# A Mamba mixer's scan rewritten with tokens on partitions and interleaved with the projections of the neighbouring stretches

## What was changed

The scan, gate and group norm now keep tokens on partitions; z and the convolved x are produced in that layout by exchanging the two operands of their products, and only the normed y is transposed, in bf16. The diagonals of the convolution are made on the host and loaded from HBM. The pre-norm of the mixer and the three conditioning products move into phase 1, and the normed input goes through HBM. In phase 2 a slot is 16 steps of the scan of one half (8 for each chunk); after each step come tiles of the next half's projections and of the previous half's output projection. A slot -1 has only projections. Weights come in pieces of 512 KB into seven buffers. States of the samples arrive transposed by the host and go through three buffers.

```diff
...
+FILL = [[("j", i, 0) for i in r] for r in
+        ((0, 1, 2), (3, 4, 5), (6, 7, 8), (9, 10, 11), (12, 13, 14), (15, 16), (17, 18), (19, 20), (21, 22), (23, 24), (25, 26),
+         (27,), (28,), (29,), (30,), (31,))]
+for _k, _cs in ((5, (0, 1)), (6, (2,)), (7, (3, 4)), (8, (5,)), (9, (6, 7))):
+    for _i, _c in enumerate(_cs):
+        FILL[_k].insert(2 * _i, ("o", _c, 0))
+for _nb in range(4):
+    FILL[11 + _nb][0:0] = [("z", _nb, 0), ("z", _nb, 1)]
+FILL[10].append(("dt", 0, 0))
...
+def conv_after(idx):
+
+    if 1 <= idx <= 16:
+        return ("b", idx - 1)
+    if idx > 16 and idx % 2 == 0:
+        return ("x", idx // 2 - 1)
+    return None
...
     def pe_p1(s):
...
-        return [(u, c) for u in SUPER[s] for c in (6, 7)]
+            if before is not None:
+                pe_ssq(before[1], 2, before[0])
+            before = (c, u)
+            if u == subs_[-1] and c in (3, 5):
+                q = (0 if s == 0 else 4) + (c == 5)
+                pe_ada(1, q, bk_.spare_aux())
+                pe_turn(1, q, bk_.spare_aux())
...
+    def sp_ring2(upto):
+        for i in range(sp2_pos[0], upto):
+            row, hf = RING2[i]
+            s = i % NSUB
+            rel, key = ring2_rel[i - NSUB] if i >= NSUB else last_of(s // 2)
+            sp.wait_ge(rel, rel.at(*key))
+            sp.wait_ge(cast[row // 4], cast[row // 4].at(3))
+            SPQ.dma_start(out=subs[s][:], in_=wsc_t[row, :, hf * 2048:(hf + 1) * 2048]).then_inc(ld_sub[s].s, ld_sub[s].up(i, by=16))
+        sp2_pos[0] = max(sp2_pos[0], upto)
...
+    def pe_j(p, idx, held):
+        T = hcols(p)
+        if idx % 2 == 0:
+            held["w"] = take2(p_xbc, p, idx + 1).rearrange("p (m k c) -> p m k c", m=2, k=KC)
+        bk = hold(bk_.p2_mm(), v_xp, p, idx)
+        pe.wait_ge(ld_h2[p % 2], ld_h2[p % 2].at(p))
+        for kc in range(KC):
+            i = P.matmul(banks[bk][:, 0:T], lhsT=held["w"][:, idx % 2, kc, :], rhs=h2[p % 2][:, kc, 0:T], start=(kc == 0), stop=(kc == KC - 1))
+        i.then_inc(p_xbc.s, p_xbc.up(p, idx))
...
+    def pe_seg(n, pr):
+        Um = cst2[:, (C_UB if n == 16 else C_U):(C_UB if n == 16 else C_U) + 128]
+        hold(4, a_E, n, pr)
+        hold(5, a_E, n, pr)
+        pe.wait_ge(g_rda, g_rda.at(n, pr))
+        for g2 in range(2):
+            i = P.matmul(banks[4 + g2][:, :], lhsT=Um, rhs=rda[:, pr % 2, g2 * 512:(g2 + 1) * 512], start=True, stop=True)
+        i.then_inc(p_seg.s, p_seg.up(n, pr))
...
+    def act_E(n, pr):
+        act.wait_ge(p_seg, p_seg.at(n, pr))
+        if pr >= 2:
+            act.wait_ge(v_M, v_M.at(n, pr - 2))
+        elif n > 0:
+            act.wait_ge(v_M, v_M.at(n - 1, pr + 2))
+        A.activation(out=E[:, pr % 2, :], in_=two_banks(4), func=AF.Exp).then_inc(a_E.s, a_E.up(n, pr))
...
+    def dve_mask(n, pr):
...
+        V.tensor_tensor(out=Mh[:, pr % 2, :].rearrange("p (g h t) -> p g h t", g=2, h=4),
+                        in0=E[:, pr % 2, :].rearrange("p (g h t) -> p g h t", g=2, h=4),
+                        in1=CBm[:, 2 * pr:2 * pr + 2, :].unsqueeze(2).broadcast_to([128, 2, 4, 128]), op=ALU.mult).then_inc(
+            v_M.s, v_M.up(n, pr))
...
+    def act_ysq(n, q):
+        act.wait_ge(g_yz, g_yz.at(n, q))
+        A.activation(out=ty[:, q % 2, :], in_=yz[:, q * 512:(q + 1) * 512], func=AF.Square).then_inc(a_ysq.s, a_ysq.up(n, q))
...
+    def dve_red(n, q):
...
+        V.tensor_reduce(out=gs[:, 2 * q:2 * q + 2], in_=ty[:, q % 2, :].rearrange("p (g e) -> p g e", g=2), axis=mybir.AxisListType.X,
+                        op=ALU.add).then_inc(v_red.s, v_red.up(n, q))
...
+    def pe_step(n, u):
+        if u == 0:
+            pe_begin(n)
+        elif u == 1:
+            pe_cb(n)
+        elif u == 2:
+            pe_seg(n, 0)
+        elif u == 3:
+            pe_seg(n, 1)
+        elif u == 4:
+            pe_seg(n, 2)
+        elif u == 5:
+            pe_seg(n, 3)
+        else:
+            pe_st(n, u - 6)
+
+    def pe_late(n, u):
+        if u == 3 and n > 0:
+            pe_yT(n - 1)
+        elif u >= 4:
+            pe_y(n, u - 4)
+
+    def act_step(n, u):
+        if u == 0:
+            act_btm(n)
+            if n > 0:
+                act_ysq(n - 1, 2)
+        elif u == 1:
+            act_small(n)
+            if n > 0:
+                act_stb(n - 1)
+                act_ysq(n - 1, 3)
+        elif u == 2:
+            if n > 0:
+                act_grstd(n - 1)
+            act_dte(n)
+            act_E(n, 0)
+        elif u == 3:
+            act_E(n, 1)
+        elif u == 4:
+            if n > 0:
+                act_ygT(n - 1)
+            act_E(n, 2)
+        elif u == 5:
+            act_E(n, 3)
+        else:
+            act_ysq(n, u - 6)
+
+    def dve_step(n, u, tile):
+        if u == 0:
+            dve_sm(n)
+            tile()
+            if n > 0:
+                dve_red(n - 1, 2)
+        elif u == 1:
+            tile()
+            dve_CB(n, 0)
+            dve_CB(n, 1)
+            tile()
+            dve_dtmp(n)
+            dve_xdt(n)
+            tile()
+            if n > 0:
+                dve_red(n - 1, 3)
+        elif u == 2:
+            for g in range(8 if n > 0 else 0):
+                dve_norm(n - 1, g)
+                if g % 3 == 2:
+                    tile()
+        elif u == 3:
+            tile()
+            dve_mask(n, 0)
+        elif u == 4:
+            tile()
+            dve_mask(n, 1)
+            tile()
+            dve_y(n, 0)
+        elif u == 5:
+            tile()
+            dve_mask(n, 2)
+            tile()
+            dve_y(n, 1)
+        elif u == 6:
+            tile()
+            dve_mask(n, 3)
+            tile()
+            dve_red(n, 0)
+            dve_ST(n, 0)
+            tile()
+            dve_y(n, 2)
+        else:
+            tile()
+            dve_ST(n, 1)
+            tile()
+            dve_red(n, 1)
+            dve_y(n, 3)
+
+    def pool_step(n, u):
+        if u == 0 and n > 0:
+            pool_gate(n - 1, 3)
+        elif u == 1:
+            pool_rda(n, 0)
+        elif u == 2:
+            pool_rda(n, 1)
+            pool_std(n)
+        elif u == 3:
+            pool_rda(n, 2)
+            pool_xdtd(n)
+        elif u == 4:
+            pool_rda(n, 3)
+            pool_sk(n, 0)
+            pool_sk(n, 1)
+        elif u == 5:
+            pool_sk(n, 2)
+            pool_sk(n, 3)
+            pool_gate(n, 0)
+        elif u >= 6:
+            pool_gate(n, u - 5)
+
+    def pe_slot(s, held):
+        for k in range(16):
+            if 0 <= s <= 7:
+                pe_step(2 * s + k // 8, k % 8)
+            if k == 0 and s >= 0:
+                pe_conv(s, "x", 15, held)
+            for t in tiles_of(s, k):
+                pe_tile(s, t, held)
+            if 0 <= s <= 7:
+                pe_late(2 * s + k // 8, k % 8)
...
+    def pe_sample(held):
...
+        for b in range(S):
+            pe.wait_ge(v_Cm, v_Cm.at(b))
+            pe.wait_ge(a_s0, a_s0.at(b))
+            for g in range(NG):
+                i = P.matmul(banks[g // 2][:, (g % 2) * 256:(g % 2 + 1) * 256], lhsT=Cm[b % 2][:, g, :], rhs=S0bf[b % 2][:, g * 256:(g + 1) * 256],
+                             start=(b == 0 and g % 2 == 0), stop=(b == S - 1 and g % 2 == 1))
+            i.then_inc(p_ys0.s, p_ys0.up(b))
+            pe.wait_ge(v_Bm, v_Bm.at(b))
+            pe.wait_ge(g_xdtd, g_xdtd.at(n, 1))
+            for hf in range(2):
+                hold(4 + 2 * hf, v_ns, b, hf)
+                hold(5 + 2 * hf, v_ns, b, hf)
+                for g in range(4 * hf, 4 * hf + 4):
+                    i = P.matmul(banks[4 + g // 2][:, (g % 2) * 256:(g % 2 + 1) * 256], lhsT=Bm[b % 2][:, g * 128:(g + 1) * 128],
+                                 rhs=xdtd[:, g * 256:(g + 1) * 256], start=True, stop=True)
+                i.then_inc(p_ns.s, p_ns.up(b, hf))
...
+    def sp_s0(b):
+        if b >= 3:
+            sp.wait_ge(st_s0[b % 3], st_s0[b % 3].at(b - 3))
+        elif b < 2:
+            sp.wait_ge(v_xdt, v_xdt.at(14 + b))
+            sp.wait_ge(g_sk, g_sk.at(14 + b, 3))
+        else:
+            sp.wait_ge(st_so, st_so.at(0))
+        SPQ.dma_start(out=S0[b % 3][:], in_=sst[b]).then_inc(ld_s0[b % 3].s, ld_s0[b % 3].up(b, by=16))
...
-            P.matmul(banks[bk][:, :], lhsT=negib[:], rhs=killb[:].rearrange("p a t -> p (a t)"), start=True, stop=False)
...
-        def ytr(q):
-            hold(2, v_yf, *t, q)
-            pe.wait_ge(v_y, v_y.at(*t, q))
-            for i_ in range(4):
-                i = P.transpose(out=banks[2][:, i_ * 128:(i_ + 1) * 128], in_=m.y_tm[:, q % m.NB, i_ * 128:(i_ + 1) * 128], identity=ident)
-            i.then_inc(p_yT.s, p_yT.up(*t, q))
...
-        def gss(q):
-            hold(3, v_yg, *t, q)
-            pe.wait_ge(g_ysq, g_ysq.at(*t, q))
-            for gg in range(2):
-                for i2 in range(2):
-                    i = P.matmul(banks[3][:, gg * 128:(gg + 1) * 128], lhsT=ones_g[:], rhs=m.ysq[:, q % m.NB, 2 * gg + i2, :],
```

(212 more changed lines are left out.)

1666 lines of the change are left out of this document (811 added, 855 removed).

## The program it belongs to

```python
def mamba2_mixer(h, conv_state, ssm_state, w_in, conv_w, conv_b, dt_bias, a_log, d_skip, norm_g, w_out):
    zxbcdt = h @ w_in                                   # 1024 -> 2048 z, 4096 xBC, 32 dt
    xp = concatenate([conv_state, xbc], axis=1)
    conv = conv_b + sum(xp[:, k:k + l] * conv_w[k] for k in range(4))
    xs, bm, cm = split(silu(conv))                      # 2048, 8 x 128, 8 x 128
    dt = softplus(dt_raw + dt_bias)
    y, new_ssm = ssd_scan(xs, dt, -exp(a_log), bm, cm, ssm_state)
    y = (y + xs * d_skip) * silu(z)
    yg = rms_norm(y in 8 groups of 256, norm_g)
    return yg @ w_out, xp[:, l:], new_ssm

def ssd_scan(...):                                      # chunks of 128 tokens, 32 heads, 8 groups
    decay = exp(where(causal, acum[t] - acum[s], -inf))
    y_diag = ((C B^T) * decay) @ (x * dt)
    chunk_states = B^T @ (x * dt * decay_to_end)
    state = state * chunk_decay + chunk_states          # chunk after chunk
    y_off = (C @ entering_state) * exp(acum)
```

## Baseline

| what | value |
|---|---|
| time, median of 3 runs | 3516.8 us (3492.9 to 3749.2) |
| the profiled execution's own time | 3495.5 us |
| its span | 3494.4 us |
| busy PE / PEld / DVE / ACT / POOL | 77% / 51% / 44% / 28% / 21% |
| granted clock of TensorE, mean | 0.852 |
| chain of waits that ended last | PE 53%, DVE 17%, POOL 8%, DMA 7%, issue 7%, ACT 5% |
| phase 2, from its first projection to the end of the sample tokens | 1158 to about 2885 us |

### Profiler output for the unedited kernel

How to read it: one execution, slowest core, us unless ns; L and a number is a source line. 1 busy time by engine, 2 the same in 40 slices (tenths; PEclk the granted TensorE clock), 3 DMA queues, 4 the chain that set the end, 5 groups by cost and what they waited for, 6 DMA issues and landing times.

```text
span 3494.4 us, 55747 instructions; the slowest of 8 cores (3466.8 to 3494.4 us)
## 1 busy us (share of the span) xinstructions
PE 2674.9 (77%) x18435; PEld 1791.5 (51%) x18466; DVE 1546.4 (44%) x4208; ACT 994.1 (28%) x2086; POOL 725.8 (21%) x1068
## 2 busy tenths in 40 slices
PE   2898999778988858594959595958575444998898
PEld 0365565255655637373838383737363322664465
DVE  0663321664411646454545554555554532422432
ACT  1523311423310324242323242323232213312421
POOL 0000000000000343434343535353541120000000
PEclk9999999889989969696969696979685656999899
DMA  9086596254596506070607060706075524335341
GB/s 233 23 197 104 91 144 148 82 109 85 110 174 163 188 2 216 7 259 1 218 1 266 1 218 1 266 1 212 1 220 145 164 102 109 73 61 137 75 73 49
DMA packets 118708, 412.79 MB, mean 118 GB/s; under 512 B 6800, under 2 KB 73744, under 8 KB 81312
## 3 DMA queue, kind: packets, MB, share of 16 engines
q1 hardware_dynamic: 97600, 272.18, 23.3%
q0 software_dynamic: 20832, 137.03, 21.6%
HBM read 471.13 MB, written 64.27 MB: 153 GB/s over the span
## 4 chain that ended last, share of the span: by engine, by line
PE 53%; DVE 17%; POOL 8%; DMA 7%; issue 7%; ACT 5%; SPq 1%; DVEq 0%; ACTq 0%; POOLq 0%
PE bank L814 13%; PE bank L824 13%; PE bank L1719 4%; DVE sb_arena L1281 3%; PE bank L1234 3%; PE bank L742 3%; PE bank L795 3%; DVE sb_arena L1297 3%; PE bank L687 2%; POOL sb_arena L1590 2%; PE bank L1359 2%; POOL sb_arena L1566 2%; POOL sb_arena L1593 2%; DVE sb_arena L1517 2%; POOL sb_arena L1578 2%
## 5 line engine op out<-in xcount | busy, mean ns | idle before, releaser
L814 PE MATMUL bank<-sb_arena,sb_wslot 128*128 128x384 bf16 (+1 forms) x3072 | 503.1, 325 | 49.1 <-ACT sb_arena L624 25.3
L824 PE MATMUL bank<-sb_arena,sb_wslot 128*128 128x384 bf16 (+1 forms) x3072 | 481.4, 318 | 3.1 <-DMA sb_wslot<-w_all 3.1
L814 PEld LDWEIGHTS bank<-sb_arena,sb_wslot 128*128 128x128 bf16 x3072 | 306.0, 100 | 244.9 <-issue 78.6
L824 PEld LDWEIGHTS bank<-sb_arena,sb_wslot 128*128 128x128 bf16 x3072 | 301.0, 98 | 176.0 <-issue 5.3
L849 DVE SCALAR_TENSOR_TENSOR sb_arena<-bank,sb_arena 128x384 bf16<-128x384 f32 (+1 forms) x384 | 204.2, 535 | 297.9 <-ACT sb_arena L837 297.6
L427 POOL DMA_DIRECT2D sb_wslot<-w_all x88 | 48.1, 548 | 1309.3 <-PE bank L814 664.6
L668 DVE SCALAR_TENSOR_TENSOR sb_arena<-bank,sb_modT,sb_arena 128x384 f32<-128x384 f32 x144 | 82.3, 573 | 480.4 <-PE bank L824 399.7
L1241 PE MATMUL bank<-sb_arena,sb_wslot 128*128 128x256 bf16 (+1 forms) x2304 | 285.0, 268 | 0.0
L1312 POOL TENSOR_SCALAR sb_arena<-sb_arena,sb_pfmt 128x128 bf16<-128x128 bf16 x576 | 212.3, 385 | 349.1 <-PE bank L1223 268.0
L837 ACT ACTIVATE sb_arena<-bank 128x384 f32<-128x384 f32 (+1 forms) x384 | 180.5, 473 | 280.2 <-PE bank L814 277.1
L1359 PE MATMUL bank<-sb_arena 128*128 128x512 f32 x272 | 177.1, 739 | 94.9 <-POOL sb_arena L1556 79.1
(11 more groups left out here) (170 smaller groups left out, 4098.1 us busy)
## 6 DMA issues: line engine op xcount, KB each, us to landing
sb_wslot<-wsc SPq DMA_DIRECT2D x144, 1024.0 KB, 7.2
sb_wslot<-w_all POOLq DMA_DIRECT2D x88, 1024.0 KB, 12.0
sb_wslot<-w_ada SPq DMA_DIRECT2D x48, 1024.0 KB, 9.1
wsc<-w_all POOLq DMA_DIRECT2D x16, 1024.0 KB, 40.1
sb_arena<-sst SPq DMA_DIRECT2D x32, 512.0 KB, 5.3
ssm_s<-sb_arena POOLq DMA_DIRECT2D x32, 512.0 KB, 5.3
sb_arena<-xsc SPq DMA_DIRECT2D x9, 1024.0 KB, 13.9
xsc<-sb_arena POOLq DMA_DIRECT2D x8, 1024.0 KB, 12.2
```

What stands on the lines that cost most here:

```text
L814: i = P.matmul(banks[bk][:, 0:tok(u)], lhsT=held[k][:, j % 4, kc, :], rhs=h_s[u % 3][:, kc, 0:tok(u)], start=(kc == 0), stop=(kc == KC - 1))
L824: i = P.matmul(banks[bk][:, 0:tok(u)], lhsT=held[c][:, kc, :], rhs=hid_s[u % 3][:, kc, 0:tok(u)], start=(kc == 0), stop=(kc == 31))
```

## Measured

New time over old: 0.928, so faster.

The changed kernel takes 3269.8 us (median of 4 runs, 3241.7 to 3373.4) against 3504.9 us of the kernel before in the same runs. The ratio is 0.928, 95% interval 0.918 to 0.938. 3130 us were predicted, with 3010 to 3290 as the range.

A forecast was written before the change was run, and what follows sets the result against it. TensorE's row of work was taken to bound phase 2. Eight slots save 312 us, slot -1 and phase 1 cost 95, samples gain 160: 377 us off about 3505 gives 3130 us, 8 times in 10 between 3010 and 3290.

The forecast's parts named there:

- start values of the sum: Times read from the earlier profile: 172 us for a half of phase 2, 355 us for the sample tokens.
- TensorE carries the longest row of work, and its waits can be filled: Phase 2: TensorE busy only 124 of a half's 172 us, clock 0.81, as the scan's short products wait for other engines.
- A slot holds some 110 us of TensorE work: Phase 2: about 25 us a half of TensorE products removed, an estimated 12 us added; other engines hold less than 110.
- 133 us a slot: Phase 2: each slot takes 133 us, with gaps left by two projection banks and engines that work in order.
- ScalarE's table loads, if in TensorE's path, make a slot over 180 us: Phase 2 rival: about 24 silu/exp table loads a half, 1.28 us each; kernel about 3580 us; chance of slower 0.04.
- Saved by the eight halves, 312 us: Phase 2: eight slots each save 39 us against the half before, 312 us in all.
- Slot -1 costs about 70 us: Start of phase 2: projections with no scan beside them add about 70 us.
- Phase 1 longer by about 25: Phase 1: pre-norm and conditioning products moved there lengthen it by about 25 us.
- Phase 3 stays: Phase 3: its time does not change.
- Sample tokens from 355 to 195 us: Sample tokens: projections move into slot 7, states need no transposes and have three buffers; a gain of 160 us.

## Looking back

### Why the prediction held, and where its terms missed

The main cause of the measured gain, from 3505 to 3242 to 3254 us, is that eight halves of the Mamba mixer went from 177.3 us each to 140.5 (means of the cores; after the change a half's stretch is called a slot). It has two parts of like size. With the new scan and layout but all projections in one block after each scan, a slot took 157.5 us and the kernel 3366 us; so about 20 us of a half come from the lighter layout, the convolution's diagonals from HBM, and the norm and the conditioning products moved out, which that run does not tell apart, and about 17 us come from the interleaving, which took the kernel from 3366 to 3242 to 3254 us. The sample tokens gave 118 us more; slot -1, the projections of the first half with no scan beside them, and the longer phase 1 cost 108 and 51 us on the profiled cores.

The prediction was 3130 us, between 3010 and 3290: some 375 us less, of which about 250 came. The direction and the mechanism held. The number is inside the range by the range's width, as nearly every term of the sum was too favourable; only the start values of the sum erred the other way.

- "TensorE carries the longest row of work, and its waits can be filled": right. Its busy time in a slot is 108 of 142 us against 124 of 172, and the granted clock rose from 0.81 to 0.93. With the projections in one block it was 114 us at 0.85.
- "A slot holds some 110 us of TensorE work": right in number, 106 to 109 us. The reason given, 25 us of products less and 12 more, is about half of it: at full clock the work fell by some 12 us, from 111 to 99 (an estimate: busy time times granted clock in stretches of 4 us), while the busy time fell by 21, from 128 in the mean of the halves. The other 9 us are the higher clock, which the term did not name.
- "133 us a slot": too short by 7.5 us. The term named two banks for the projections and engines that work in order as the reason for gaps. What the runs showed is that the interleaving sets GpSimd's long operations beside VectorE's small copies. Two copies of 3 columns, some 170 ns each, averaged 789 and 401 ns and held one copy for up to 6.07 us; with them kept clear of GpSimd a slot fell from 140.5 to 134.3 us. With the projections in a block they cost 215 and 169 ns, but there GpSimd's operations held up the norm (1899 ns in place of 708), for which TensorE waited 141 us over eight slots.
- "ScalarE's table loads, if in TensorE's path, make a slot over 180 us" (the strongest rival): the loads came nearly as counted, 168 in eight slots, or 21 against the 24 named, but a slot took 140.5 us. The time that went with it, 3580 us, needs slots of about 190 us; by the other terms of the sum 180 us make 3504. Without the loads between silu and exp a slot fell by 4.7 us only: most of the 27 us of loads a slot lie in ScalarE's slack, as it is busy for 68 of 142 us. The Trainium skill, page "ScalarE: Activation LUTs", section "Table sets: the hidden batching unit", advises to batch activations by set; the trace agrees that alternation loads a table each time (1283 ns), and 4.7 us a slot is what it cost here.
- Saved by the eight halves, 312 us: measured 289 on the profiled cores. The start value was too low: a half takes 177.7 us from its first product to that of the next, and not the 172 of the stretch that was read. This hid part of the long slot.
- "Slot -1 costs about 70 us": it took 108 on the profiled core. TensorE is busy for 68 us in it, so the term fits its busy time; it left out the waits. The convolution waited 29 us, 17 of them for ScalarE and VectorE still at the last norm and 10 behind VectorE's preparation of small weights, whose DMA came late; another 13 us were waits for DMA.
- "Phase 1 longer by about 25": 38 us in the mean of the cores.
- "Phase 3 stays": it took 6 us more on the profiled cores.
- "Sample tokens from 355 to 195 us": the stretch of 355 us held the end of the last half; they took 331, and now 213. The step for the states went from 11.6 us a sequence to 8.4 us; ScalarE still waited 104 us for their DMA (143 before) at 236 GB/s, so the third buffer did not end that wait. That reading comes from the trace and was not tried by a run.

Together the missed terms make up 3254 against 3130 us: 38 from slot -1, 26 from phase 1 on that core, 42 from the samples' gain, 23 from the halves, 6 from phase 3, less 11 as the profiled kernel before took 3494 and not 3505 us.

With the copies kept clear of GpSimd and exp in place of silu, a slot took 127.7 us, 12.8 less than the changed kernel's 140.5. That is what the held-up copies and the table loads cost; it is no measure of the interleaving without collisions, as the order with the projections in a block has its own, at the norm, and was not run without them. In the kernel of 127.7 us a slot, TensorE is idle for 201 us over the eight slots of the slowest core, 95 of them in waits for VectorE's cast. By its trace 78 of these stand behind the norm or a large product, held up beside GpSimd's operations; no run took these operations away, so what that would bring is not shown.

### What to carry to other kernels

Work laid between the steps of a serial chain fills TensorE's idle time and keeps its clock up, but it also places engines side by side that were apart: before sizing the gain, list which of VectorE's operations within SBUF will now run beside GpSimd's longest ones, and which ScalarE functions will alternate. Keep small copies in the path out of GpSimd's way (take them from PSUM where the data still is), then see which operation now stands beside GpSimd in their place, as part of the hold-up moves on to it. Look also at the maximum of a short instruction beside its median. A pipeline's fill stage costs its waits too, not only the busy time of its longest engine.

### What the runs showed of the hardware that was not expected

A VectorE copy of 128 x 3 bf16 within SBUF, 172 ns at the median, lasted up to 6069 ns, and the one followed in the timeline lasted over three GpSimd operations in a row (5.97 us), not only over one. Taken from PSUM the same copy lasted 162 to 168 ns in all 256 cases, and the insertion, written as a reduction over an axis of length one, 100 to 160 ns. When the copies were gone, part of the wait appeared at the next operations with two operands in SBUF: 4883 ns instead of 2483 ns at the mean for a product, and three operations of the norm took 6.71 us beside three of GpSimd, where three alone took 1.26 us.
